# Combining expert results in the rounded type, with gate and up weights loaded in 16 KB rows and used in pairs

### Which function is being tuned?

```python
def hier_moe(x, rg_w, rg_b, re_w, re_b, w_gate, w_up, w_down):
    ...
    gates = g_val * e_val
    ids = g_idx * EXPERTS_PER_GROUP + e_idx
    combine = jnp.sum(jax.nn.one_hot(ids, N_EXPERTS, dtype=jnp.float32) * gates[..., None], axis=1)
    hg = jnp.einsum('nd,edf->nef', xt, w_gate)
    hu = jnp.einsum('nd,edf->nef', xt, w_up)
    a = jax.nn.silu(hg) * hu * combine[:, :, None].astype(x.dtype)
    out = jnp.einsum('nef,efd->nd', a, w_down)
    return out.reshape(B, T, D)
```

### What does the change do?

1. From the second expert on, a gate or up unit holds half of the contraction of one matrix (16 KB per partition in one transfer) and not a quarter of both. Two units, one of gate and one of up, are used together by two `gate_up` steps; `ring_used` goes up by two after the second. The loads of the first expert, and the first unit of the second, still go out as two transfers of 8 KB rows.
2. Gate and up products now lie on partitions 0 to 63 and 64 to 127 of the PSUM bank, 512 columns each, so SiLU and the product run on 64 partitions x 512 and not 128 x 256, and the transposes of `turn_a` are four of 64 rows.
3. The expert's result is scaled by its gate weights and split into a rounded part (`high`, ScalarE) and the remainder (`low`, VectorE); `combine` multiplies both with a one-hot matrix without weights, in the rounded type. The gate weights per slot are read back on VectorE (`turned_places`).
4. `xT` has one buffer and not two; other small tiles move.

```diff
--- before.py
+++ after.py
@@ -193,16 +193,22 @@
     beaten = at("beaten", YT_HI0 + 20 * KB, [P, 3 * (NG + 1), 4, 8])
     lgT = at("lgT", LATE + 13 * KB, [P, 3 * P])
     G0 = YT_HI0
-    xT = [at(f"xT{s}", G0 + s * 4 * KB, [P, PAIRS, 4, C]) for s in range(2)]
-    y_sb = at("y_sb", G0 + 8 * KB, [P, HD])
+    xT = at("xT", G0, [P, PAIRS, 4, C])
+    y_hi = at("y_hi", G0 + 8 * KB, [P, HD], F32R)
     group_slot = at("group_slot", G0 + 12 * KB, [P, 3, P], F32R)
-    order = at("order", G0 + 13 * KB + 512, [P, EG, P])
-    gated = at("gated", G0 + 15 * KB + 512, [P, EG, 2, C])
-    gatedT = at("gatedT", G0 + 17 * KB + 512, [P, EG, P])
-    a_sb = at("a_sb", G0 + 19 * KB + 512, [P, FH])
-    aT = at("aT", G0 + 20 * KB + 512, [P, FT // 2, 2, C])
+    gated = at("gated", G0 + 13 * KB + 512, [P, EG, 2, C])
+    placeT = at("placeT", G0 + 15 * KB + 512, [P, EG, P], F32R)
+    y_lo = at("y_lo", G0 + 17 * KB + 512, [P, HD], F32R)
+    aT = at("aT", MISC, [P, FT // 2, 2, C])
+    a_sb = at("a_sb", G0 + 4 * KB, [C, F])
+    order = at("order", MISC + KB, [P, EG, P])
+    gates_of = at("gates_of", G0 + 21 * KB + 512, [P, 3, NE])
+    gate_of_slot = at("gate_of_slot", G0 + 21 * KB + 704, [P, NG, EG])
+    told = at("told", CO + 2464, [P, NG, 3 + 2 * EG])
+    member = at("member", CO + 2640, [P, 3, NR], F32R)
     last_aT = at("last_aT", G0 + 13 * KB + 512, [P, FT // 2, 2, C])
-    last_y = at("last_y", G0, [P, HD])
+    last_hi = at("last_hi", G0, [P, HD], F32R)
+    last_lo = at("last_lo", G0 + 8 * KB, [P, HD], F32R)
     all_silu = at("all_silu", MISC - 16 * KB, [P, F])
     all_act = at("all_act", MISC - 14 * KB, [P, F])
     all_actT = at("all_actT", MISC - 12 * KB, [P, FT, P])
...
@@ -307,6 +311,7 @@
     xT_full, xT_ready = S("xT_full"), S("xT_ready")
     silu_ready, a_ready = S("silu_ready"), S("a_ready")
     aT_full, aT_ready = S("aT_full"), S("aT_ready")
+    y_hi_ready = S("y_hi_ready")
     y_ready, acc_full, acc_read = S("y_ready"), S("acc_full"), S("acc_read")
     one_of_ready, ln_nat_in = S("one_of_ready"), S("ln_nat_in")
     ln_hi_ready, ln_lo_ready = S("ln_hi_ready"), S("ln_lo_ready")
@@ -381,7 +386,7 @@
         ORDER += [(e, u) for u in range(PAIRS)] + [(e - 1, u) for u in range(PAIRS, UNITS)]
     ORDER += [(NE - 1, u) for u in range(PAIRS, UNITS)]
     AT = {unit: i for i, unit in enumerate(ORDER)}
-    DMAS = [2 if u < PAIRS else 1 for e, u in ORDER]
+    DMAS = [2 if u < PAIRS and (e == 0 or (e, u) == (1, 0)) else 1 for e, u in ORDER]
 
     def slot(i):
 
@@ -400,6 +405,8 @@
         e, u = ORDER[i]
         s, h, c = slot(i), u // 2, 4 * (u % 2)
         src = (gate_v, up_v)[n]
+        if e:
+            src, c = gate_v, 4 * n
         sp.dma_start(gu_w[s][:, n, :].rearrange("p (c f) -> p c f", c=4), src[:, e, h, c:c + 4, :])\
           .then_inc(unit_full[s], 16)
 
@@ -1144,8 +1151,9 @@
             if i >= FIRST:
                 sp.wait_ge(ring_used, units_used(i))
             if u < PAIRS:
-                for n in range(2):
-                    load_half(sp, i, n)
+                sp.dma_start(gu_w[s][:, :, :].rearrange("p g c -> p (g c)"),
+                             (gate_v, up_v)[u % 2][:, e, u // 2, :, :].rearrange("p c f -> p (c f)"))\
+                  .then_inc(unit_full[s], 16)
             else:
                 sp.dma_start(down_w[s][:, :, :].rearrange("p j d -> p (j d)"),
                              down_v[:, e, u - PAIRS, :, :].rearrange("p j d -> p (j d)"))\
@@ -1291,7 +1299,7 @@
 
             g, k = where(e)
             pe.wait_ge(y_ready, e + 1)
-            y = last_y if e == NE - 1 else y_sb
+            parts = (last_hi, last_lo) if e == NE - 1 else (y_hi, y_lo)
             if k == 0:
                 pe.wait_ge(gatedT_ready, g + 1)
                 if g:
@@ -1299,10 +1307,12 @@
             for q in range(2):
                 if e == NE - 1 and q:
                     pe.wait_ge(y_ready, NE + 1)
-                for h in range(2):
-                    half = slice(C * h, C * (h + 1))
-                    last = pe.matmul(ps[:, ACC + 2 * h + q, :], gatedT[half, k, :],
-                                     y[half, 512 * q:512 * (q + 1)], start=(k == 0), stop=(k == EG - 1))
+                for n, y in enumerate(parts):
+                    for h in range(2):
+                        half = slice(C * h, C * (h + 1))
+                        last = pe.matmul(ps[:, ACC + 2 * h + q, :], placeT[half, k, :],
+                                         y[half, 512 * q:512 * (q + 1)], start=(k == 0 and n == 0),
+                                         stop=(k == EG - 1 and n == 1))
                 if e == NE - 1 and q == 0:
                     last.then_inc(acc_half, 1)
             if k == EG - 1:
@@ -1315,19 +1325,28 @@
                       start=False, stop=False)
 
         def gate_up(e, j):
-            i = AT[e, j]
             pe.wait_ge(xT_ready, FILLS * e + j + 1)
             if e and j == 0:
                 pe.wait_ge(a_ready, e)
-            pe.wait_ge(unit_full[slot(i)], all_in(i))
-            w = gu_w[slot(i)][:, :, :].rearrange("p g (c f) -> p g c f", c=4)
+            if e == 0:
+                i = AT[e, j]
+                pe.wait_ge(unit_full[slot(i)], all_in(i))
+                sides = [gu_w[slot(i)][:, side, :].rearrange("p (c f) -> p c f", c=4) for side in range(2)]
+                used = 1
+            else:
+                at_half = [AT[e, j // 2 * 2 + side] for side in range(2)]
+                if j % 2 == 0:
+                    for i in at_half:
+                        pe.wait_ge(unit_full[slot(i)], all_in(i))
+                sides = [gu_w[slot(i)][:, j % 2, :].rearrange("p (c f) -> p c f", c=4) for i in at_half]
+                used = 2 * (j % 2)
             for c in range(4):
-                x = xT[e % 2][:, j, c, :]
+                x = xT[:, j, c, :]
                 for side in range(2):
-                    last = pe.matmul(ps[C * side:C * (side + 1), GU, :], x,
-                                     w[:, :, c, FH * side:FH * (side + 1)],
+                    last = pe.matmul(ps[C * side:C * (side + 1), GU, :], x, sides[side][:, c, :],
                                      start=(j == 0 and c == 0), stop=(j == PAIRS - 1 and c == 3))
-            last.then_inc(ring_used, 1)
+            if used:
+                last.then_inc(ring_used, used)
 
         def turn_a(e):
             pe.wait_ge(a_ready, e + 1)
@@ -1341,7 +1360,9 @@
             if e + 1 in (3, 4, 5):
                 pe.wait_ge(ln_spread, (3, 5, 8)[e - 2])
             for c in range(FT // 2):
-                last = pe.transpose(ps[:, bank, P * c:P * (c + 1)], a_sb[:, c:FH:2], ident[:, :])
+                for h in range(2):
+                    last = pe.transpose(ps[:, bank, P * c + C * h:P * c + C * (h + 1)],
+                                        a_sb[:, FH * h + c:FH * (h + 1):2], ident[0:C, 0:C])
             last.then_inc(aT_full, 1)
 
         def down(e, between=None):
@@ -1433,7 +1454,7 @@
             act.wait_ge(xT_full, n)
             for c in range(4):
                 hc = 4 * (j % 2) + c
-                last = act.activation(xT[e % 2][:, j, c, :], ps[:, fill_bank(e, j), P * c:P * c + C],
+                last = act.activation(xT[:, j, c, :], ps[:, fill_bank(e, j), P * c:P * c + C],
                                       ACT.Identity, bias=gbT[:, 1, j // 2, hc:hc + 1],
                                       scale=gbT[:, 0, j // 2, hc:hc + 1])
             last.then_inc(xT_ready, 1)
@@ -1443,24 +1464,27 @@
             act.wait_ge(aT_full, e + 1)
             act.copy(to[:, :, :, :].rearrange("p c h s -> p (c h s)"), ps[:, bank, 0:FH]).then_inc(aT_ready, 1)
 
-        def results(e, turned):
+        def high(to, src, g, k):
+
+            act.activation(to, src, ACT.Copy, scale=gate_of_slot[:, g, k:k + 1]).then_inc(y_hi_ready, 1)
+
+        def results(e):
+            g, k = where(e)
             if e < NE - 1:
                 turned_a(e)
             if e % EG == 0 and e:
                 root(e // EG - 1)
-            if turned:
-                act.wait_ge(gatedT_full, turned)
-                act.copy(gatedT[:, :, :].rearrange("p k s -> p (k s)"), ps[:, MS, :]).then_inc(gatedT_ready, 1)
             if e == NE - 2:
                 turned_a(NE - 1)
             if e == NE - 1:
                 act.wait_ge(half_down, 1)
-                act.copy(last_y[:, 0:512], ps[:, GU, :]).then_inc(y_ready, 1)
+                high(last_hi[:, 0:512], ps[:, GU, :], g, k)
             act.wait_ge(ring_used, AT[e, UNITS - 1] + 1)
             if e == NE - 1:
-                act.copy(last_y[:, 512:HD], ps[:, MS, :]).then_inc(y_ready, 1)
+                high(last_hi[:, 512:HD], ps[:, MS, :], g, k)
             else:
-                act.copy(y_sb[:, :].rearrange("p (b c) -> p b c", b=2), ps[:, Y:Y + 2, :]).then_inc(y_ready, 1)
+                act.wait_ge(gatedT_ready, g + 1)
+                high(y_hi[:, :].rearrange("p (b c) -> p b c", b=2), ps[:, Y:Y + 2, :], g, k)
```

(46 more changed lines are left out.)

### What did one profiled run look like?

How to read it: one execution, slowest core, us unless ns; L and a number is a source line. 1 busy time by engine, 2 the same in 40 slices (tenths; PEclk the granted TensorE clock), 3 DMA queues, 4 the chain that set the end, 5 groups by cost and what they waited for, 6 DMA issues and landing times.

```text
span 888.1 us, 11130 instructions
## 1 busy us (share of the span) xinstructions
PE 842.9 (95%) x4734; PEld 558.0 (63%) x4734; DVE 285.5 (32%) x387; ACT 264.6 (30%) x471; POOL 21.2 (2%) x37
## 2 busy tenths in 40 slices
PE   5999999999999999998999999999999998898993
PEld 5989999999999999996433333433333333333331
DVE  5374474433764544426001002133003120031203
ACT  5234232322233232313423322432223321222101
POOL 0000000000001000000000000010000100000000
PEclk9999999999999999998999999999999999999997
DMA  9655553565544885587998999999999999999980
GB/s 291 197 144 128 190 166 127 192 201 161 155 143 146 285 286 185 158 321 275 375 423 352 427 420 424 426 422 422 424 425 418 423 427 422 421 424 423 425 357 34
DMA packets 91135, 267.84 MB, mean 302 GB/s; under 512 B 13850, under 2 KB 68944, under 8 KB 69641
## 3 DMA queue, kind: packets, MB, share of 16 engines
q1 hardware_dynamic: 85930, 258.45, 75.8%
q0 software_dynamic: 1920, 5.30, 1.5%
q10 hardware_dynamic: 3238, 3.43, 1.2%
HBM read 263.07 MB, written 11.54 MB: 309 GB/s over the span
## 4 chain that ended last, share of the span: by engine, by line
PE 70%; DMA 18%; DVE 6%; ACT 3%; SPq 2%; issue 1%; POOL 0%; POOLq 0%; ACTq 0%; DVEq 0%
PE ps L1327 16%; PE ps L501 12%; PE ps L503 12%; PE ps L502 12%; DMA gu_w<-in_expert_w_up 7%; PE ps L1361 6%; DMA down_w<-in_expert_w_down 4%; PE ps L1263 3%; DMA out<-xg,sample_row 3%; DMA xg<-z_rows,row 2%; SPq L403 2%; DMA raw<-in_w_in 1%; ACT xT L1436 1%; PE ps L1207 1%; DVE xg L1684 1%
## 5 line engine op out<-in xcount | busy, mean ns | idle before, releaser
L1327 PE MATMUL ps<-gu_w,xT 128*64 128x512 f32 x1024 | 235.0, 601 | 12.6 <-DMA gu_w<-in_expert_w_up 11.8
L1327 PEld LDWEIGHTS ps<-gu_w,xT 128*64 128x64 f32 x1024 | 72.6, 137 | 140.0 <-issue 136.0
L501 PE MATMUL ps<-xT_hi,w_hi 128*128 128x320 f32 x512 | 159.2, 311 | 0.0
L709 DVE TENSOR_TENSOR w_lo<-raw,w_hi 128x2048 fp32r<-128x2048 f32 x50 | 114.5, 2290 | 137.0 <-ACT w_hi L701 134.8
L503 PE MATMUL ps<-xT_hi,w_lo 128*128 128x320 f32 x512 | 158.2, 309 | 0.0
L502 PE MATMUL ps<-xT_lo,w_hi 128*128 128x320 f32 x512 | 158.2, 309 | 0.0
L701 ACT ACTIVATE w_hi<-raw 128x2048 fp32r<-128x2048 f32 x49 | 93.8, 1915 | 207.6 <-DMA raw<-in_w_in 137.8
L1436 ACT ACTIVATE xT<-ps,gbT 128x64 f32<-128x64 f32 x256 | 82.2, 406 | 153.5 <-PE ps L1263 153.5
L1361 PE MATMUL ps<-down_w,aT 128*64 128x512 f32 x480 | 106.5, 596 | 0.6
L1706 DVE TENSOR_TENSOR a_sb<-ps,a_sb 128x256 f32<-128x256 f32 x16 | 6.8, 424 | 289.1 <-ACT a_sb L1491 289.1
L501 PEld LDWEIGHTS ps<-xT_hi,w_hi 128*128 128x128 f32 x512 | 96.1, 188 | 0.5
(11 more groups left out here) (267 smaller groups left out, 554.8 us busy)
## 6 DMA issues: line engine op xcount, KB each, us to landing
gu_w<-in_expert_w_gate SPq DMA_DIRECT2D x64, 1024.0 KB, 13.4
gu_w<-in_expert_w_up SPq DMA_DIRECT2D x64, 1024.0 KB, 15.8
down_w<-in_expert_w_down SPq DMA_DIRECT2D x32, 2048.0 KB, 23.3
raw<-in_w_in SPq DMA_DIRECT2D x34, 1024.0 KB, 5.4
raw<-in_w_out SPq DMA_DIRECT2D x16, 1024.0 KB, 5.3
tok<-in_x_prompt SPq DMA_DIRECT2D x2, 1024.0 KB, 6.3
z_rows<-z_part ACTq DMA_DIRECT2D x8, 256.0 KB, 6.0
tok<-in_x_sample SPq DMA_DIRECT2D x1, 512.0 KB, 9.8
```

What stands on the lines that cost most here:

```text
L501: pe.matmul(out, wh[:, t, col], hi[:, kt, :], start=(n == 0 and t == 0), stop=False)
L709: dve.tensor_tensor(w_lo[k][:, :], raw[k][:, :], w_hi[k][:, :].bitcast(FP32), ALU.subtract)\
L1327: last = pe.matmul(ps[C * side:C * (side + 1), GU, :], x, w[:, :, c, FH * side:FH * (side + 1)], start=(j == 0 and c == 0), stop=(j == PAI ...
```

### What were the times without the change?

| | us |
|---|---|
| median of 3 runs (lowest to highest) | 891.53 (889.98 to 893.04) |
| the profiled execution | 890.04 |
| its span | 888.1 |
| TensorE busy | 842.9 (95%) |
| VectorE busy | 285.5 (32%) |
| ScalarE busy | 264.6 (30%) |

### What was predicted before the run?

From 500 us on the DMA engines were taken to bound the expert stage. Terms of -4.2 (transfer rate), +5.3 (gaps in the queue) and -0.6 us (tail) gave about 0.5 us slower: 892 us, range 885 to 899.

### Did it help?

Run time went up by 0.79%.

| | before | after |
|---|---|---|
| median, us (6 runs each) | 890.79 (888.55 to 893.82) | 897.65 (895.23 to 901.53) |
| the profiled execution, us | 890.04 | 901.53 |
| its span, us | 888.1 | 899.6 |

The ratio is 1.0079, with a 95% interval of 1.0056 to 1.0102: slower by about 7 us.

A forecast was written before the change was run, and what follows sets the result against it.

The forecast's parts named there:

- the rate: Expert stage, gate and up loads: 16 KB rows move about 428 GB/s, not 418, gaining 3.5 to 5 us (-4.2 in the sum).
- the tail: After the last weights: one 1.99 us combine shrinks by about 0.9 us, VectorE's subtraction gives back about 0.3; -0.6 in sum.
- the dry queue: Weight loads near 475 us: slots come free in pairs, later loads slip about 4 us; 4 to 6 us lost, +5.3 in sum.
- Only transfers can move the end: Expert stage from 500 us: only transfer rate, a queue gap or the tail after the last weights can move the end.
- The engines: Expert stage: the 1.99 us combine shortens, SiLU on 64 lanes grows about 0.2 us per expert, hidden where DMA bounds.

### Why the forecast of little change left out one cost, and was right in its range

The forecast was 892 us, 0.5 us slower, in a range of 885 to 899; 897.65 us were measured, a ratio of 1.0079.

**The cause.** The loss comes, for the most part, from gate and up units being used two at a time. With that alone put into the kernel before, in two halves, each half cost: giving back two units together made it 0.32% slower (interval 0.18 to 0.45%; the two medians, 893.37 and 889.8 us, are 0.40% apart), waiting for two units before the first step of a pair made it 0.47% slower (interval 0.29 to 0.66%; medians of 894.08 and 889.8 us). Together that is 0.79%. The two halves were not run in one kernel without the rest, so the sum assumes that they add. The nearest run, the changed kernel with 8 KB rows but still in pairs, was 1.08% slower than the kernel before. The combine part alone, with the old loads, made no difference (889.12 us against 889.94, ratio 0.9993, interval 0.9982 to 1.0005).

The loss is there when the last expert begins. In three variants that keep the pairs (the sums put first, 8 KB rows, the load part alone) its first step waited for weights and started at 844.08, 843.88 and 840.86 us, against 833.15 before; their profiled executions took 899.9, 898.49 and 897.87 us, against 890.04.

That 0.79% is also the loss of the whole change is in part chance, for the change gains something too. With the sizes that the runs give (2.8 us for the late release, 4.2 for the late start, some 2 gained by the rate and 0.4 in the tail) the sum is about 4.6 us by this estimate, and 6.9 were measured. For the other 2 us no run accounts: SiLU on 64 partitions was never run alone, and the two halves may cost more together.

**The step that failed: pairs were priced as a late release, not as a late start.** The forecast's sum had 5.3 us for the dry queue and nothing for TensorE, which must find both units of a pair landed before it begins. In this stage, which the DMA engines bound, a step that needs two units started later by up to a unit's transfer (4.95 us for 2 MB at 424 GB/s), and little at the last expert makes up for it: with waits in pairs alone, the third gate and up step of the last expert started at 846.78 us and not at 843.09 us, and TensorE then worked on without a wait for weights. That half cost 0.47%, about 4.2 us; in its profiled execution, the fastest of six, 2.3 us.

**The dry queue: right place, too large.** The forecast gave 4 to 6 us. With the late release alone the DMA engines moved 390 GB/s in 440 to 520 us and not 405, which is 3.0 us, and the kernel took 0.32% longer, 2.8 us. In its profiled execution the last expert began 4.0 us later (837.19 us against 833.15).

**The rate: right mechanism, too large.** The forecast counted 3.5 to 5 us, from stretches of 5 us in which 418 and 428 GB/s were moved. Rows of 16 KB for gate and up did raise the rate, from 423 or 424 GB/s to 427 to 430 in 640 to 700 us. But 418 was not the rate of the stage: over 575 to 860 us the kernel before moved 422 GB/s and the changed one 424, which is 0.5%, about 1.4 us; two variants with the same rows and shorter waits moved 425, about 2 us. Between pairs with 8 KB rows (ratio 1.0108) and pairs with 16 KB rows (1.0079) lie 0.29%, 2.6 us; the intervals overlap, so the gain is likely and not shown. Part of it may be spent by what the larger rows do to others: the scatter of finished rows, which the gather into the same buffer waits for, took 15.7 us in the changed kernel and 11.1 us with 8 KB rows. The Trainium skill, page "DMA: Bandwidth & Descriptors", section "Queues, rings and completion order", says that each DMA engine takes turns between queues and drains a whole packet of one before it goes to the next; transfers of another queue would then wait longer if larger rows make larger packets. The measured scatters agree in direction, and between 570 and 760 us the profile counts 5311 packets for 77.38 MB in the weights' queue with 16 KB rows and 8857 for 77.62 MB with 8 KB rows; no run here shows the order in which the packets were taken.

**"Only transfers can move the end" held before and not after.** In the profiled execution of the changed kernel TensorE did not wait for weights at all. It waited 12.6 us for two groups' rows and 11.9 us for ScalarE ahead of down. Yet the waits for rows are not the cause. With the sums put ahead of the read-back on VectorE, they fell to 8.0 us and the time stayed (898.76 us), as a wait of 2.7 us for the last expert's weights appeared. With 8 KB rows they fell to 2.3 us, and 7.9 us of waits for weights took their place (899.3 us). Two chains end within a few microseconds of each other, and each hides the other.

**The engines.** SiLU was to grow by 0.2 us per expert, hidden where DMA bounds. It grew from 0.38 to 0.59 us (means of 16), as forecast; the product on VectorE, which the forecast left out, from 0.42 to 0.69. TensorE's wait for the copy behind them was 1.19 us for each of ten experts, since the shorter combine no longer covers it. With the new combine alone, on SiLU over 128 partitions, ten such waits came to 8.5 us and the kernel was no slower (889.12 us): there they were hidden. With the load part alone the same waits were 0.39 us each, 3.9 us in all, and the kernel took 895.66 us (ratio 1.0063). This ratio and the 1.0079 of the whole change have overlapping intervals, so what these waits cost at the end of the changed kernel is not settled.

**The tail: right.** One combine shrank from 1.92 to 1.12 us, where 0.9 us less were forecast. With the combine part alone the time from the last wait for weights to VectorE's final statistics went from 873.67 - 863.41 = 10.26 us to 871.64 - 861.77 = 9.87 us, 0.4 us where 0.6 were forecast.

That the measured time fell into the range is in part luck: the gain of the rate and the loss of the dry queue were both about twice too large, so that these errors cancelled, and the late start that was left out was small enough for a range of 14 us.

### What carries over to other kernels?

Where a stream of loads bounds a stage, ask of each change of its units three things: when a slot is given back, how much must have landed before the consumer's first step, and what a larger row does to other queues. Here a step that had to wait for two units cost about 4 us, where one unit's transfer takes 4.95 us, and that was more than the better transfer rate gave. When a wait grows after a change, take that wait away before it is called the cause: the next chain may stand right behind it.

### What did the runs show of the hardware that was not expected?

Larger rows in one queue slowed row transfers in another. The scatter of a group's sample rows took a median of 15.7, 16.3 and 16.0 us (two scatters each) in the three profiled kernels with 16 KB gate and up rows, and 11.1 to 13.1 us in the five with 8 KB rows, at nearly the same total rate (422 to 424 GB/s between 570 and 760 us).

A wait cost more than its length. After the 6.46 us wait for rows near 625 us the changed kernel's next gate and up step took 5.69 us and the one after it 3.65. The mean granted clock over the 20 us around it was 0.83 of the full 2.4 GHz, so a part of that stretch ran at 1.2 GHz:

```profile
620.00:640.00 20.00, 14.35 (x58) 5.40 (x60) 7.31 (x5) 3.88 (x12) 0.00 (x0) 0.83 0.95 394
```

The 2.76 us wait ahead of the last expert with the load part alone did the same: that step took 5.35 us. So did a wait of 2.77 us in the kernel before, with a step of 5.35 us behind it at 813.07 us (granted clock 0.68 over 813.0 to 818.4 us), so this is not peculiar to the change. The extra time does not go by the length of the wait: with waits in pairs, 3.16 us of waiting were followed by a step of 6.60 us (granted clock 0.55 over 816.4 to 823.0 us).
